# One kernel, two blocks: the order of ScalarE's first work, and of the query products and rankings, in the expert stage

## The edit

Before the loop only heads 0 and 1 remain on TensorE, head 1's later scores move into group 0 behind V row 4, and the product of head h moves from group h-3 to group h-2. Its second half is done in two matmuls a row over four rows (rows 3 to 6 in group 0, rows 0 to 3 after that), its scores two rows later. On VectorE units 2 to 7 are each ranked in the group just before their own, one step a row in rows 3 to 14; units 8 and 9 in group 7; the first coefficients come after U row 0 of group 1 instead of row 2. On ScalarE the gates of units 0 and 1, the Gelu and the diagonals of unit 0 stand ahead of the copies that TensorE doesn't need first.

```diff
@@ -30,7 +30,7 @@
 UNITS = TT * HEADS
 AHEAD = 2
 RING = 16
-WQ_FIRST = 3
+WQ_FIRST = 2
 SUMMED = 6
 GLA_H, GLA_DK, GLA_DV, GLA_SUB = 4, 128, 256, 16
 GLA_G = GLA_H * TT
@@ -288,16 +288,16 @@
 
         def ranked(n):
 
-            return {0: (), 1: (2,), 2: (3, 4)}.get(n, (n + AHEAD,) if n + AHEAD < UNITS else ())
+            if n < HEADS:
+                return {0: (), HEADS - 1: (HEADS, HEADS + 1)}.get(n, (n + 1,))
+            return (n + AHEAD,) if n + AHEAD < UNITS else ()
 
         def rank_row(m, step):
 
-            if m == 2:
-                return 3 + step // 2
-            if m == 3:
+            if m == HEADS:
                 return step // 2
-            if m < HEADS:
-                return 10 + step // 2
+            if m < HEADS + 2:
+                return 8 + step // 2
             return 3 + step
 
         def slot_of(seq):
@@ -1008,9 +1008,11 @@
 
             def rest_scores(h):
 
-                settle()
                 if h:
+                    e.wait_ge(act.sem, act.value(1))
                     need("sc_ready", 2 * h)
+                else:
+                    settle()
                 for b in range(2):
                     for q in range(2 if b == 0 else 0, 4):
                         t, s = 2 * b + q // 2, q % 2
@@ -1043,12 +1045,6 @@
             for j in range(2):
                 e.wait_ge(act.sem, act.value(1))
                 rest_matmuls(w1, j)
-            rest_scores(1)
-            w = slot(DC)
-            for j in range(2):
-                for k in range(DC):
-                    wq_matmul(w, j, k)
-            scores_of(2)
             need("keysT_ready", 4)
 
             def turn_p(k):
@@ -1117,6 +1113,7 @@
                 if n % HEADS == HEADS - 1 and n < UNITS - 1:
                     tokens(n // HEADS + 1)
                 h = WQ_FIRST + n
+                late_by = 3 if n == 0 else 0
                 if h < HEADS:
                     w = slot(DC)
                     for k in range(DC):
@@ -1124,9 +1121,13 @@
                 for k in range(TOPK):
                     if n < UNITS - 1 or k >= SUMMED:
                         v_row(n, k)
-                    if h < HEADS and k < DC:
-                        wq_matmul(w, 1, k)
-                        if k == DC - 1:
+                    if h < HEADS:
+                        if late_by <= k < late_by + 4:
+                            for q in range(2):
+                                wq_matmul(w, 1, 2 * (k - late_by) + q)
+                        if n == 0 and k == 4:
+                            rest_scores(1)
+                        if k == late_by + 5:
                             scores_of(h)
                     if n == HEADS - 2 and k in (4, 8, 12):
                         if k == 4:
@@ -1960,13 +1961,10 @@
             keys_evac(2)
             keys_evac(3)
             rest_evac(0, (1,))
+            gate_exp(0)
             rest_scores(0)
-            rest_evac(1)
-            rest_scores(1)
-            wq_evac(2)
-            sc_evac(2)
-            gate_exp(0)
             gate_exp(1)
+            rest_evac(1, (0,))
             for n in range(UNITS):
                 for m in ranked(n):
                     gate_exp(m)
@@ -1974,6 +1972,9 @@
                 if n and n % HEADS == 0:
                     sums(n // HEADS - 1)
                 diagonals(n)
+                if n == 0:
+                    rest_evac(1, (1,))
+                    rest_scores(1)
                 h = WQ_FIRST + n
                 if h < HEADS:
                     wq_evac(h)
@@ -2657,7 +2658,7 @@
                     u_row(n, k)
                     if k == 1 and n == HEADS:
                         modulation(0, bank=0)
-                    if k == 2 and n == 1:
+                    if k == 0 and n == 1:
                         gate_sum(0)
                         coefs(0)
                     if k == 8 and n > HEADS and n % HEADS == 1:
```

## The program it belongs to

```python
def peer(n, w_q, sub_keys, expert_u, expert_v):
    q = (nf @ w_q).reshape(t, PEER_HEADS, D_KEY)          # 512 tokens, 8 heads, 256
    q1, q2 = q[..., :D_KEY // 2], q[..., D_KEY // 2:]
    s1 = jnp.einsum("thd,hkd->thk", q1, sub_keys[:, 0])
    s2 = jnp.einsum("thd,hkd->thk", q2, sub_keys[:, 1])
    v1, i1 = lax.top_k(s1, TOPK)                          # TOPK = 16
    v2, i2 = lax.top_k(s2, TOPK)
    cand = (v1[..., :, None] + v2[..., None, :]).reshape(t, PEER_HEADS, TOPK * TOPK)
    vals, ci = lax.top_k(cand, TOPK)
    ...
    idx = (e1 * N_KEYS + e2).reshape(t, PEER_HEADS * TOPK)
    gates = jax.nn.softmax(vals, axis=-1)
    ...
    def block(args):                                      # 128 tokens at a time
        ug = expert_u[ib]
        act = jax.nn.gelu(jnp.einsum("td,tkd->tk", xb, ug)) * gb
        vg = expert_v[ib]
        return jnp.einsum("tk,tkd->td", act, vg)
```

## The kernel as it stood

| | |
|---|---|
| time, median of 3 runs | 2911.33 us (2903.06 to 2913.89) |
| span of the profiled execution | 3042.4 us |
| TensorE busy | 2677.6 us, 88% |
| VectorE busy | 1474.4 us, 48% |
| ScalarE busy | 620.5 us, 20% |
| GpSimd busy | 1654.9 us, 54% |
| gathers (`software_dynamic` queue) | 549.52 MB, 47.3% of the 16 DMA engines' span |
| dot product of one U row (L2625) | 1218 ns |

### One profiled run, no edit

The page is one execution under the profiler, slowest core; times in us unless marked ns, Lnnn a source line. Parts: engine busy times, 40 slices in busy tenths (PEclk is TensorE's granted clock), DMA queues, the critical chain, the costliest instruction groups (busy, mean ns, idle before and its releaser), DMA issues.

```text
span 3042.4 us, 26784 instructions
## 1 busy us (share of the span) xinstructions
PE 2677.6 (88%) x9041; PEld 1592.6 (52%) x9041; DVE 1474.4 (48%) x3288; ACT 620.5 (20%) x1309; POOL 1654.9 (54%) x1272
## 2 busy tenths in 40 slices
PE   8996999777777777777888999999999998999999
PEld 7653443322222222223333557678888854678887
DVE  6864556566565556556665452344414524221121
ACT  2221222111212211212122231321110123221100
POOL 5304666666666666666666378145655501156654
PEclk9997999999999899999999999999999999999999
DMA  6347999999999999999999844125436320122232
GB/s 203 111 131 271 391 379 387 361 371 371 366 377 385 356 375 371 372 366 368 369 385 373 304 152 139 42 96 174 147 102 211 117 73 28 42 84 96 96 108 84
DMA packets 325193, 725.19 MB, mean 238 GB/s; under 512 B 24868, under 2 KB 187602, under 8 KB 325090
## 3 DMA queue, kind: packets, MB, share of 16 engines
q0 software_dynamic: 150720, 549.52, 47.3%
q1 hardware_dynamic: 136930, 136.64, 13.9%
q10 hardware_dynamic: 37440, 37.75, 3.8%
HBM read 721.74 MB, written 2.10 MB: 238 GB/s over the span
## 4 chain that ended last, share of the span: by engine, by line
PE 55%; POOL 14%; issue 9%; DMA 7%; DVE 7%; another core or an unknown queue 6%; ACT 2%; SPq 0%; POOLq 0%; DVEq 0%; ACTq 0%
POOL arena L1546 10%; PE ps L676 9%; PE ps L672 9%; PE ps L668 9%; PE ps L970 8%; POOL work L1546 4%; DMA arena<-in_expert_v_dram,arena 2%; PE ps L934 2%; DMA arena<-in_expert_u_dram,arena 2%; PE ps L1235 2%; PE ps L625 2%; PE ps L883 1%; PE ps L614 1%; DVE arena L2625 1%
## 5 line engine op out<-in xcount | busy, mean ns | idle before, releaser
L970 PE MATMUL ps<-arena 128*128 128x512 f32 x1512 | 757.2, 631 | 223.8 <-DMA arena<-in_expert_v_dram,arena 118.1
L970 PEld LDWEIGHTS ps<-arena 128*128 128x128 f32 x1512 | 276.6, 196 | 666.2 <-issue 401.1
L2625 DVE CUSTOM_DVE_ANT_0 arena<-arena,ps 128x1024 f32<-128x1024 f32 x384 | 464.9, 1218 | 294.5 <-DMA arena<-in_expert_u_dram,arena 204.9
L1546 POOL DMA_INDIRECT arena<-in_expert_v_dram,arena x384 | 361.9, 942 | 293.1 <-issue 113.9
L1546 POOL DMA_INDIRECT arena<-in_expert_u_dram,arena x384 | 362.5, 944 | 142.8 <-issue 111.5
L1523 POOL TENSOR_TENSOR wlo<-wring,whi_f 128x2048 fp32r<-128x2048 f32 (+1 forms) x60 | 303.0, 5050 | 22.5 <-DVE n_lo L2748 11.9
L970 PE MATMUL ps<-work,arena 128*128 128x512 f32 x512 | 248.7, 613 | 43.2 <-DMA work<-in_expert_v_dram,arena 28.7
L1517 POOL TENSOR_SCALAR whi_f<-wring 128x2048 fp32r<-128x2048 f32 (+1 forms) x60 | 125.2, 2086 | 288.7 <-DMA wring<-in_ffn_w_in_dram 170.2
L672 PE MATMUL ps<-n_hi,wlo 128*128 128x512 f32 x1024 | 255.2, 391 | 1.8 <-POOL wlo L1523 1.8
L672 PEld LDWEIGHTS ps<-n_hi,wlo 128*128 128x128 f32 x1024 | 191.8, 188 | 44.8 <-POOL wlo L1523 3.4
L2841 DVE TENSOR_TENSOR arena<-ps,arena 128x512 f32 (+1 forms) x44 | 30.4, 692 | 355.2 <-PE ps L676 355.2
(11 more groups left out here) (395 smaller groups left out, 3654.8 us busy)
## 6 DMA issues: line engine op xcount, KB each, us to landing
wring<-in_ffn_w_in_dram SPq DMA_DIRECT2D x44, 1024.0 KB
arena<-in_ada_w_dram ACTq DMA_DIRECT2D x24, 1024.0 KB, 5.4
wring<-in_ffn_w_out_dram SPq DMA_DIRECT2D x16, 1408.0 KB
wring<-in_gla_w_in_dram SPq DMA_DIRECT2D x12, 1024.0 KB
arena<-in_ada_w_dram POOLq DMA_DIRECT2D x12, 1024.0 KB, 5.9
work<-in_ada_w_dram ACTq DMA_DIRECT2D x12, 1024.0 KB, 5.3
wring<-in_w_in_dram SPq DMA_DIRECT2D x9, 1024.0 KB
wring<-in_w_q_dram SPq DMA_DIRECT2D x8, 1024.0 KB
```

What stands on the lines that cost most here:

```text
L970: mm = e.matmul(ps[:, 6 + q, :], diag[:, k, :], slot_of(s)[:, q * 512:(q + 1) * 512], start=first, stop=last)
L1546: e.indirect_dma_start(slot_of(seq), None, table, bass.IndirectOffsetOnAxis(ap=idx_flat[:, n * TOPK + k:n * TOPK + k + 1], axis=0)).then_i ...
L2625: inc(e.tensor_tensor_reduce(slot_of(s), slot_of(s), ps[:, 4:6, :].rearrange("p a k -> p (a k)"), 1.0, 0.0, ALU.mult, ALU.add, dots[:, n % ...
```

## Forecast, written ahead of the run

The prediction took the expert stage to be limited by its gathers, DMA engines full except at the start. Groups losing 10 to 17 us and 7 us more DMA idling were summed to about 17 us more, 2928 us, range 2893 to 2955.

## Timing with the edit

New time over old: 1.0052, so slower.

The changed kernel took 2922.69 us (median of 5 runs, 2912.88 to 2930.91), the kernel before 2905.59 us beside it (5 runs, 2900.66 to 2913.89). The ratio is 1.0052, with a 95% interval of 1.0034 to 1.0069: slower by half a per cent, 17 us.

A forecast was written before the change was run, and what follows sets the result against it.

The forecast's parts named there:

- V rows start at about 275 instead of 295: Start of the expert stage: ScalarE's 13.6 us wait remains, half a product (7 us) follows, then V rows start.
- some 25 us of transfer: Start of the expert stage, kernel before: two 20 us stretches at 112 and 192 GB/s instead of about 400 lost this.
- idle there for about 32 us, 7 more than now: Group 0: scores of head 2 come after V row 8, near 301, indices near 322, so DMA idles.
- Groups of 48 to 49 us against 46: Later groups: scores to indices takes about 21 us; five times 2 to 3 us, 10 to 17 us lost.
- The strongest other way: ScalarE's wait does not recur, V rows start near 254, most of 25 us won, groups lose under 10: 2895 us.

The follow-up runs named there:

- the second profile: The kernel before, unchanged, profiled once more because the first profiled execution took 3042 us; one execution, 2900.01 us, span 2898.4 us.

## Review

### Why the prediction was right, and which of its steps were wrong

The forecast was 2928 us, 17 us more than before, with a range of 2893 to 2955; the kernel took 2922.69 against 2905.59, 17 us more. The sign and the size were right, and so were the two places in which the loss was looked for: transfer idle before unit 2, and longer groups behind it. That the sum came out to the microsecond is luck. Its terms are 10 to 17 us for the groups (five times 2 to 3 is 10 to 15) and 7 us for the idle transfers, less a gain for the earlier V rows that it doesn't price; the reasons given for the terms were in part wrong.

**The main cause.** The products of heads 2 to 7 come a group later on TensorE, and with them the scores. With ScalarE's new order alone the kernel took 2909.05 us (ratio 1.0010, 0.9994 to 1.0025), with the rankings later alone 2906.07 us (1.0002, 0.9991 to 1.0013): neither costs time that can be measured. With products and rankings later and ScalarE's order as before it took 2925.92 us (1.0071, 1.0043 to 1.0099): that is the loss. A product can't be moved so without its ranking, as the scores must come first, so the two could not be parted further; but the ranking by itself is free. In the traces the expert stage ends 12.4 us late with the change, and the whole span is 12.9 us longer.

**How it costs, as the traces show it.** In the kernel before, the gathers keep the DMA engines at 398 to 410 GB/s. Late scores take them off that rate twice. First, the scores of head 2 come behind V row 8, the indices of unit 2, which GpSimd needs for its next gathers, are ready at 294.9 us instead of 278.4, GpSimd stands still for 15.8 us, and from 290 to 310 us the rate is 288 GB/s instead of 400: 5.6 us of transfer lost. Then, from 310 to 526 us, it is 389 instead of 407, 9.6 us lost: a product's scores, a group later, leave VectorE nothing to rank until they come; U rows, gathers and the last V rows wait in turn, and TensorE's next product stands behind those. Laid beside the kernel with the rankings later alone, which has the same order of rankings and early scores, the lost transfer adds up to an estimated 11.7 us (5.6 before unit 2, 4.8 from 310 to 526 us, 1.3 up to 614), and the last U row is 11.5 us later.

TensorE has little room to catch up. Before the change it does one and a half products from 240.6 to 264.0 us, and for more than half of that time V rows can't start anyway: the coefficients of unit 0 need its last U row, which lands at about 250, and even with ScalarE's new order they start at 254.0. The change leaves it half a product there; between 227 and 304 us it waits 11.4 us instead of 3.0. The work is still to be done: six groups have a product among their V rows instead of five. Such a group takes about 44 us even in the kernel before, where the next ones without a product take 39.3 to 42.6; and from 310 to 526 us TensorE is busy 205 of 216 us with the change. In the one group that has a product only with the change the loss is 5.9 us at once, and 3.0 in the group after; in the four groups before that it is 5.9 us together. How the loss would split if the stop before unit 2 or the ring of waits were removed alone, no run shows; nor was the product's denser second half (two of its matmuls a row instead of one) tried alone.

Step by step:

- *"V rows start at about 275 instead of 295"*, because a wait of 13.6 us on ScalarE would recur. Wrong on both sides: it is in the first profile of the kernel before alone, an execution of 3042 us, and in none of the seven other profiles. V rows start at 264.0 before and at 254.0 after. What caused it wasn't found.
- *The start loses "some 25 us of transfer"* in the kernel before. Wrong for the same reason: in the second profile the DMA engines move 398 GB/s and more in every window from 230 to 614 us. There was nothing to win, and the 10 us by which V rows start sooner shorten nothing: U row 0 of unit 2 starts at 299.7 against 299.6.
- *DMA "idle there for about 32 us, 7 more than now"*, while the indices of unit 2 are awaited. The cause was right and the cost near, but by two errors that cancel: GpSimd stands still for 15.8 us and the queue drains on, so that 5.6 us of transfer are lost, where the kernel before loses none there. The indices were foreseen near 322, 47 us after the first V row, and came at 294.9, 41 us after it.
- *Groups of 48 to 49 us against 46.* The direction was right, both sizes were too long: 45.7 us from unit 2 to unit 7 with the change (228.5 / 5) against 43.3 before (216.7 / 5), 2.4 us a group, inside the 2 to 3 that were forecast. That mean is luck in part: four of the five lose 0.5 to 2.1 us, and the fifth 5.9, because it has a product only with the change, which the sum didn't count. The reason given was wrong too. It was that a ranking would spread over eleven U rows and take 21 us from scores to indices; the code ranks in rows 8 to 13, and it takes 14.0 us, about as before. With the rankings two rows sooner the kernel took 2920.05 us (1.0046, 1.0029 to 1.0062), no better than as changed: VectorE then waits 9.7 us for scores in the group where it waited 3.5.
- *The strongest other way, 2895 us: ScalarE doesn't wait and V rows start near 254.* Its condition came true (254.0), and its time did not, for the idle transfers that it was to win back were not there in the second profile.

The lesson of the baseline lies in the forecast itself: the profile showed a span of 3042 us against 2911 timed, and the start was priced from it all the same.

### What to carry to other kernels

Work that an engine does while the next stage can't start yet hides behind that wait; moved into the stage it can cost more than an earlier start gains: here V rows started 10 us sooner and the stage ended 12.4 us later. Before a product is moved nearer to its use, look at who waits for its result a group on, and at whether that result feeds the transfers that the product itself stands behind: such a ring can take a stage that its transfers limit off their full rate (389 GB/s instead of 407). A share of busy DMA time near 1 doesn't show this (1.01 against 1.03 there); the bytes moved do. And a profile whose span is far from the timed runs is no base for the price of a wait: profile the kernel again first.

### What the runs showed of the hardware

TensorE ran slower after short waits. In the changed kernel it waited 3.86 us before the half product, whose 16 records then took 8.80 us, against 7.03 us for the same half in a stretch without waits; the granted clock was 0.91 in both windows from 230 to 270 us, where the kernel before had 1.00. A mean of 0.91 is a mix of the two levels, 2.4 and 1.2 GHz. The Trainium skill, page "TensorE: Matmul & The Clock Gate", section "HAM oscillation — how this bites in real kernels", says that waits for data can throttle the engine so that the next matmuls start at the low clock; the trace agrees (0.91 and 8.80 us).

Gathers of 128 rows of 4 KB ran at 409 GB/s over whole stretches, with one core running (482 to 526 us of the kernel before). The Trainium skill, page "DMA: Bandwidth & Descriptors", section "Where 436 GB/s comes from", holds that about 358 GB/s binds a transfer from HBM; here the measurement is higher, and decides.

A queue of transfers hides a stopped issuer for longer than expected, up to a point: with the rankings alone later GpSimd stood still six times for 29.0 us in all, at most 7.4 at once, and the stage ended 0.9 us late, where 4 to 9 us were forecast. A single stop of 15.8 us in the changed kernel was not covered: 288 GB/s instead of 400 over 20 us.
